# Another order of the weight blocks in the second feed-forward product of a streaming encoder

## The edit

The order of the 14 right-hand units changes: T3_0 moves from fourth to seventh place, behind the three B units of the second half. The tables that tell when a product is opened and closed, the waits of TensorE and the place of the T3_1 sum follow. Besides, the conversions of the third and fourth of these units (unit numbers 18 and 19 of a chunk), which stood ahead of and behind the rectifying of the last pair of z on ScalarE, and the first of them ahead of its squaring on VectorE, now stand behind the whole handling of that pair. The units before were converted in the same order.

```diff
-RHS = ("B22_0", "B11_0", "B21_0", "T3_0", "B22_1", "B11_1", "B21_1", "T3_1",
+RHS = ("B22_0", "B11_0", "B21_0", "B22_1", "B11_1", "B21_1", "T3_0", "T3_1",
        "T1_0", "T2_0", "T1_1", "T2_1", "T4_0", "T4_1")
-DVE_SUM_BEHIND = {0: 0, 5: 1, 6: 2, 8: 3}
+DVE_SUM_BEHIND = {0: 0, 3: 1, 6: 2, 8: 3}
-OPENED = {"Q3": 0, "Q1": 1, "C31": 1, "Q2": 2, "Q7": 3, "Q5": 8, "E": 8, "Q6": 9, "Q4": 12}
-CLOSED = {"Q3": 4, "Q1": 5, "Q2": 6, "C31": 6, "Q7": 7, "Q5": 10, "Q6": 11, "E": 13, "Q4": 13}
+OPENED = {"Q3": 0, "Q1": 1, "C31": 1, "Q2": 2, "Q7": 6, "Q5": 8, "E": 8, "Q6": 9, "Q4": 12}
+CLOSED = {"Q3": 3, "Q1": 4, "Q2": 5, "C31": 5, "Q7": 7, "Q5": 10, "Q6": 11, "E": 13, "Q4": 13}
@@ TensorE, chunk
                     elif idx == 3:
+                        pe.wait_ge(zs_lo, c * 4 + 4)
+                    elif idx == 4:
+                        pe.wait_ge(za_lo, c * 4 + 4)
+                    elif idx == 6:
                         pe.wait_ge(relu_ready, c * 4 + 3)
-                    elif idx == 4:
-                        pe.wait_ge(zs_lo, c * 4 + 4)
-                    elif idx == 5:
-                        pe.wait_ge(za_lo, c * 4 + 4)
...
-                    if idx in (0, 1, 2, 3, 8, 9, 12):
-                        pe.wait_ge(o_added, c * 18 + {0: 3, 1: 4, 2: 5, 3: 6, 8: 8, 9: 9, 12: 11}[idx])
+                    if idx in (0, 1, 2, 6, 8, 9, 12):
+                        pe.wait_ge(o_added, c * 18 + {0: 3, 1: 4, 2: 5, 6: 6, 8: 8, 9: 9, 12: 11}[idx])
@@ ScalarE, chunk
-                    if pr == 3 and not is_last:
-                        convert(c0, lap, 18)
                     rectified(c0, lap, c, pr)
-                    if pr == 3 and not is_last:
-                        convert(c0, lap, 19)
...
-                    for k in range(18, CONVS):
+                    for k in range(16, CONVS):
                         convert(c0, lap, k + 2)
-                        if k == 18:
+                        if k == 17:
                             sums_hi(c, 3, 3)
@@ VectorE, chunk
-                    if pr == 3 and not is_last:
-                        convert(c0, lap, 18)
                     squared(c, pr)
...
-                    for k in range(17, CONVS + 1):
+                    for k in range(16, CONVS + 1):
```

## The computation

```python
h = rmsnorm(x, g_ffn_pre[l])
z = jnp.square(jax.nn.relu(h @ w_ff1[l]))
return x + rmsnorm(z @ w_ff2[l], g_ffn_post[l])
```

## Baseline

| | before |
|---|---|
| median of 3 runs | 1931.28 us (1930.31 to 1931.3) |
| the profiled execution's own time | 1931.3 us |
| its span | 1929.7 us |
| TensorE busy | 1899.3 us (98%) |
| VectorE busy | 1087.6 us (56%) |
| ScalarE busy | 769.1 us (40%) |
| GpSimd busy | 255.3 us (13%) |
| share of the chain that ended last | PE 95%, DVE 3% |

### One profiled run, no edit

One profiled execution on the slowest core, in us unless ns is written; L12 is line 12 of the kernel. 1 busy time (PEld: TensorE's weight loads), 2 busy tenths in 40 slices (PEclk: granted clock), 3 DMA queues, 4 the chain that ended last, 5 costly groups with the idle time before them and its releaser, 6 DMA issues.

```text
span 1929.7 us, 27718 instructions
## 1 busy us (share of the span) xinstructions
PE 1899.3 (98%) x10426; PEld 1750.7 (91%) x10426; DVE 1087.6 (56%) x1455; ACT 769.1 (40%) x1048; POOL 255.3 (13%) x306
## 2 busy tenths in 40 slices
PE   8999999999999999999999999999999999999997
PEld 8999999989999998887989889899798898998985
DVE  5664444443333424447684765856847758568556
ACT  4444434343322323335543443534434435344333
POOL 1463233220010102000010000100100001001001
PEclk8999999999999999999999999999999999999999
DMA  7458888855443436434494573673945836738531
GB/s 208 120 137 191 189 195 149 191 137 137 124 130 125 128 129 220 158 127 142 144 229 162 141 216 115 153 214 87 239 143 129 225 121 144 216 89 227 188 142 66
DMA packets 222988, 305.18 MB, mean 158 GB/s; under 512 B 16337, under 2 KB 139441, under 8 KB 221200
## 3 DMA queue, kind: packets, MB, share of 16 engines
q1 hardware_dynamic: 195056, 235.98, 42.0%
q0 software_dynamic: 27808, 67.55, 15.4%
HBM read 278.52 MB, written 10.23 MB: 150 GB/s over the span
## 4 chain that ended last, share of the span: by engine, by line
PE 95%; DVE 3%; issue 0%; ACT 0%; DMA 0%; DVEq 0%; SPq 0%; ACTq 0%
PE ps L617 19%; PE ps L619 19%; PE ps L618 19%; PE ps L1090 7%; PE ps L1091 7%; PE ps L1092 7%; PE ps L644 4%; PE ps L643 4%; PE ps L645 4%; DVE w_lo L2232 1%; PE ps L797 1%; PE ps L863 0%; PE ps L814 0%; DVE acc_a L2299 0%; PE ps L785 0%
## 5 line engine op out<-in xcount | busy, mean ns | idle before, releaser
L617 PE MATMUL ps<-ht_hi,w_hi 128*128 128x384 f32 x2000 | 675.8, 338 | 6.9 <-DVE ht_lo L1728 3.4
L619 PE MATMUL ps<-ht_hi,w_lo 128*128 128x384 f32 x2000 | 670.0, 335 | 0.0
L618 PE MATMUL ps<-ht_lo,w_hi 128*128 128x384 f32 x2000 | 669.7, 335 | 0.0
L1683 DVE TENSOR_TENSOR w_lo<-w_raw,w_hi 128x1024 fp32r<-128x1024 f32 x181 | 232.9, 1291 | 342.0 <-ACT w_hi L1175 341.8
L617 PEld LDWEIGHTS ps<-ht_hi,w_hi 128*128 128x128 f32 x2000 | 376.6, 188 | 9.4 <-issue 5.3
L618 PEld LDWEIGHTS ps<-ht_lo,w_hi 128*128 128x128 f32 x2000 | 376.5, 188 | 0.5
L619 PEld LDWEIGHTS ps<-ht_hi,w_lo 128*128 128x128 f32 x2000 | 376.4, 188 | 0.0
L1175 ACT CAST w_hi<-w_raw 128x1024 fp32r<-128x1024 f32 x181 | 189.8, 1053 | 281.9 <-PE ps L619 221.0
L2232 DVE TENSOR_TENSOR w_lo<-w_raw,w_hi 128x1024 fp32r<-128x1024 f32 x170 | 207.0, 1222 | 150.9 <-ACT w_hi L1590 150.6
L1590 ACT CAST w_hi<-w_raw 128x1024 fp32r<-128x1024 f32 x170 | 178.9, 1053 | 248.0 <-PE ps L619 136.0
L2232 DVE TENSOR_TENSOR w_lo<-x_raw,w_hi 128x1024 fp32r<-128x1024 f32 x159 | 193.7, 1221 | 113.9 <-ACT w_hi L1590 109.0
(11 more groups left out here) (321 smaller groups left out, 1933.6 us busy)
## 6 DMA issues: line engine op xcount, KB each, us to landing
w_raw<-in_w_ff_dram SPq DMA_DIRECT2D x136, 512.0 KB, 5.7
w_raw<-in_w_in_dram SPq DMA_DIRECT2D x130, 512.0 KB, 7.8
x_raw<-in_w_ff_dram SPq DMA_DIRECT2D x120, 512.0 KB, 6.0
w_raw<-in_w_out_dram SPq DMA_DIRECT2D x32, 512.0 KB, 4.0
kc<-in_cache_k_dram POOLq DMA_DIRECT2D x8, 1024.0 KB, 12.5
vc<-in_cache_v_dram POOLq DMA_DIRECT2D x8, 1024.0 KB, 13.3
w_raw<-in_w_attn_up_dram SPq DMA_DIRECT2D x16, 512.0 KB, 3.5
w_raw<-in_w_ff_dram POOLq DMA_DIRECT2D x14, 512.0 KB, 6.7
```

Source lines behind the costliest of these rows:

```text
L617: pe.matmul(out, wh[:, k, cols], x_hi[:, kk, :], start=(kk == 0), stop=False)
L618: pe.matmul(out, wh[:, k, cols], x_lo[:, kk, :], start=False, stop=False)
L619: last = pe.matmul(out, wl[:, k, cols], x_hi[:, kk, :], start=False, stop=(kk == k_last))
L1683: nc.vector.tensor_tensor(w_lo[:, u % RING, :], w_raw[:, u % RAWS, :], f32(w_hi[:, u % RING, :]), ALU.subtract).then_inc(lo_ready, 1)
```

## Measured

The kernel now needs 0.68% more time.

The changed kernel takes 1944.76 us (median of 5 runs, 1943.46 to 1946.86; 12 more lie between 1943.0 and 1947.35) against 1931.3 us before: ratio 1.0068, 95% interval 1.0057 to 1.008. It is slower by 13.5 us, and the profiled spans differ by as much (1943.2 and 1929.7 us). The forecast of "slower" held, the size did not: 4.7 us was forecast.

A forecast was written before the change was run, and what follows sets the result against it. TensorE, busy 98% of the span, was taken to bound the kernel; delays of 0.8, 0.2 and 0.3 us less 0.6 saved give about +0.7 us in each of seven chunks, +4.7 us: 1936.0 us, range 1930.0 to 1941.0.

The forecast's parts named there:

- What bounds the stage: Product stage: TensorE, busy 98% of the span, bounds; only its short waits for weights, 9.0 us in all, can change.
- The late start of B21_0: Stage entry: VectorE's handling of the last z pair precedes the conversion, ending near 1339.7, some 0.8 us late.
- The late start of B22_1: Behind the entry: another conversion, a weight sum and the row-sum correction must end before B22_1, now fourth: about 0.2 us more.
- The wait before T2_0: T3_0 and T3_1 adjacent, 1.4 us of matmuls each, against VectorE's T2_1 sum and two evictions: about 0.3 us.
- The savings: Products: short pair T3_0, B22_1 split, T3_1 sum and T1_1 transfer about 2 us earlier: some 0.6 us saved.
- The sum: All terms of the product stage together: net about +0.7 us in each of seven chunks, +4.7 us.
- The strongest way to the other side: Product stage: entry delay hidden, split short units remove most of the 9.0 us: about 1925 us; chance of faster 0.09.

## Review

### Why the prediction got the direction right and the size wrong

What was changed: the T3_0 unit moved from fourth to seventh place among the 14 weight units of a product stage, the T3_1 sum went from behind the sixth unit to behind the fourth, and two weight conversions, those of B21_0 and of the unit after it, went behind the handling of the last pair of z. A conversion here is ScalarE's cast and VectorE's subtraction, which TensorE waits for; a unit that has to wait for its conversion starts 0.06 us after that subtraction ends. The time went from 1931.3 to 1944.76 us.

**The main cause.** VectorE works in its own program order and is 56% busy over the span in both kernels, yet it is late at the few places where sums, evictions and conversions stand close together. In each of the seven chunks with such a stage TensorE waits 1.00 us before B21_0, 0.42 us before B22_1 and about 0.54 us before T2_0 in each of the two column pairs, and the second matmul behind each of these four waits is 0.11 us late as well. That is 2.99 us a chunk with small losses (by the starts of matmuls, against the undisturbed pace of 0.2287 us) where the kernel before lost 0.96 us; seven times the difference is 14.2 us, and 13.5 us were measured. Three edits show the parts: the new order of the units alone took 1937.43 us, 6.1 more than before; with the T3_1 sum moved as well it took 1946.68; with the two conversions moved on top of both, which is the changed kernel, 1944.76.

**What bounds the stage: right.** TensorE was busy for 1899.3 us before and 1901.1 us after, 98% of the span in both, while the span grew by 13.5 us. The rounded share hides the loss; the idle time does not, it grew from 30.4 to 42.1 us. The waits of the weight loads for the low part of the weights say where: 9.0 us before and 19.1 us after. The Trainium skill ("Perfetto Trace Analysis", section "Identifying the Most-Contended Engine") calls the matmuls' busy share a poor measure and points to that of the weight loads; these traces do not tell the two apart, as the first fell from 98.4% to 97.8% and the second from 90.7% to 90.0%.

**The late start of B21_0: right, a little too small.** The prediction added up rectifying, squaring, row sums, block subtraction and conversion from their durations and got 0.8 us; 1.00 us was measured, and 0.11 behind it. The chain itself was right within 0.1 us: 4.9 us forecast from the start of rectifying to the end of the conversion, 4.86 measured. The rest is the time at which TensorE wants B21_0: the prediction read it off the cast that the unit before releases (1338.93), but B21_0 had started at 1338.73. With the old order and only the two conversions moved the kernel took 1938.86 us, and B21_0 was late by the same 1.00 us.

**The late start of B22_1: right in kind, too small.** The prediction had 0.2 us; it was 0.42, and another 0.12 behind it. The T3_1 sum (1.14 us) now stands ahead of the correction of the row sums that B22_1 needs, and B22_1 comes one short unit (1.4 us) earlier. That pair of facts, not the moved conversions, sets when B22_1 may start: with the two conversions put back and the rest as changed the kernel took 1946.68 us, no less than the changed one; B21_0 was on time and B22_1 1.77 us late. Counted from the start of the stage, B22_1 began after 8.63 us there and after 8.39 us in the changed kernel, against 6.86 us at the undisturbed pace. With the T3_1 sum put back as well it took 1937.43 us and B22_1 was 0.44 us late. With that sum alone put back it took 1942.03 us, and B22_1 had no wait. The costs of the edits do not add: in the new order the moved conversions cost 4.6 us with the sum at its old place (1942.03 less 1937.43) and nothing with it at its new place (1944.76 against 1946.68).

**The wait before T2_0: the step that failed.** The prediction saw the place and the reason (T3_0 and T3_1 side by side give 1.4 us of matmuls each, while VectorE has the T2_1 sum and two evictions) but put 0.3 us for a chunk. It was about 0.66 us, with the loss right behind it, in each of the two column pairs: 1.3 us a chunk, 1.0 more than forecast, which in seven chunks is 7 of the 8.8 us by which the forecast fell short. Two errors are in it. The stage has two column pairs of the same order, and the prediction names one such wait a chunk. And the start of VectorE's work there is set by the ring of three: the cast for T1_0 begins only when B21_1 is used (1356.63), VectorE takes it up at 1357.71, then come its conversion, the sum, two evictions and the conversion for T2_0, which ended 0.1 us before T2_0 started at 1362.45. That is 5.8 us from the cast on, against 24 matmuls or 5.5 us of cover that began 0.2 us ahead of the cast. Moving nothing but the T2_1 sum one unit earlier, into 0.8 us in which VectorE was idle, took away the wait before T2_0, left one of 0.06 us before T1_0 (and 0.12 us behind it), and took the kernel from 1944.76 to 1937.43 us.

**The savings: about right in size, one of its two reasons not shown.** 0.6 us a chunk was forecast from the split of the short pair T3_0, B22_1 and the earlier T1_1 transfer. All the old losses together were 0.96 us, most of them before T1_1 and right behind it (0.66); their places are now free or counted above. The transfer did come earlier: ScalarE's cast for T1_1 waited for it in both pairs before, and no longer in the changed kernel. But with the T3_1 sum alone put back the cast waited for it again (2.0 and 1.7 us idle), and T1_1 still had no wait of its own. So the earlier transfer was not needed for that, and no run isolates what took the loss away.

**The sum.** Forecast: 0.8 + 0.2 + 0.3 - 0.6 = 0.7 us a chunk, in seven chunks 4.9 us or, as put, 4.7. Measured: 1.11 + 0.54 + 1.32 - 0.96 = 2.0 us a chunk.

**The strongest way to the other side** (the delay at the start of the stage hidden and the old waits gone, about 1925 us) had no part in it: the delay before B21_0 was in every chunk.

**What stays open.** The best of the kernels with the new order took 1937.43 us, 6.1 to 6.4 us over the kernel before: the new order alone, and the changed kernel with the T2_1 sum one unit earlier. One with the conversions and the T3_1 sum at their old places and the T2_1 sum moved earlier took 1938.57 us, since three sums then stand within 5.1 us and T1_0 is late by 0.5 and 0.95 us. Whether another placement would make the new order as fast as the old one was not tried.

### What to carry to other kernels

Before an in-order engine's work is reordered, list for each unit the time at which its consumer wants it and the sum of all that stands ahead of it in the feeder's own order, from the last point at which the feeder had to wait; a feeder that is 56% busy can be the one that costs, at the few places where several of its jobs fall under one short unit of the consumer. The Trainium skill ("Perfetto Trace Analysis", section "Optimizing Scalar/DVE Operations") speaks of such engines, not saturated but causing bubbles on others, and advises to break up instructions; no run here does that, but moving one 1.13 us operation by one unit gave back 7.3 us. Count each such place as often as it is passed (here 14 times, not 7), and do not read the price of one edit from a kernel in which another operation of the same chain is late: putting the conversions back gained 4.6 us in one arrangement and lost 1.9 us in another.

### What the runs showed of the hardware

TensorE stands idle once at the jump of the loop over chunks, in each of the eight kernels traced, for 2.5 to 3.4 us. Waits of TensorE there, in the kernel before and then in the changed one:

```profile
PE ps L617 <- issue: 2.9, 1, 2.9
```

```profile
PE ps L617 <- issue: 3.3, 1, 3.3
```

Behind the 2.9 us the kernel before ran its next 3.5 us at a mean granted clock of 0.54, nearly all of it at the lower of the two levels (1.2 and 2.4 GHz); behind the longer 3.3 us the changed kernel had its full clock. The stretches behind the jump (start and end, length, busy times, granted clock, DMA share, GB/s), before and then changed:

```profile
1399.00:1402.50 3.50, 3.50 (x12) 3.50 (x13) 0.17 (x1) 1.05 (x1) 0.00 (x0) 0.54 1.11 349
```

```profile
1407.90:1411.40 3.50, 3.49 (x20) 3.50 (x21) 0.57 (x1) 1.05 (x1) 0.00 (x0) 1.00 0.98 307
```

By starts, the slow matmuls cost 1.6 us. In seven of the eight traces 8 to 18 of the next 20 matmuls start 0.32 us apart instead of 0.174, a loss of 1.4 to 2.8 us; in the changed kernel none does. The lower clock came behind the shortest gap (2.5 us) and behind the longest (3.4 us), and not behind one of 3.3 us, so the length of the gap by itself does not tell. A difference of 1 to 3 us between two single executions can come from this place alone.

The Trainium skill ("TensorE: Matmul & The Clock Gate", section "What's actually happening") says that the clock has two levels and that, at the start of a kernel, the number of matmuls at the lower one differs between runs of the same kernel. Of the changed kernel one run was traced, so the place of a change cannot be compared here; its runs do differ in their mean granted clock, 0.993 for the longest of the five (1946.86 us) and 0.996 for the shortest (1943.46 us).
